# Pacing gathered rows by weight unit and giving half of a depthwise convolution to GpSimd

**Profile.** How to read it: one execution, slowest core, us unless ns; L and a number is a source line. 1 busy time by engine, 2 the same in 40 slices (tenths; PEclk the granted TensorE clock), 3 DMA queues, 4 the chain that set the end, 5 groups by cost and what they waited for, 6 DMA issues and landing times.

```text
span 3669.9 us, 23325 instructions
## 1 busy us (share of the span) xinstructions
PE 2170.4 (59%) x8363; PEld 1372.9 (37%) x8363; DVE 2809.8 (77%) x3528; ACT 266.3 (7%) x597; POOL 972.2 (26%) x1032
## 2 busy tenths in 40 slices
PE   8989988999999688899000265500026550003565
PEld 8988855655555357765000022200012220001221
DVE  2711394678987858766999988899998889998776
ACT  2120101320020000010000000000000000000000
POOL 0000031011222323200333333333333334333332
PEclk9999999999999898999555577755557775556777
DMA  8887896558889999952799999999999999999998
GB/s 284 270 297 241 277 393 257 173 206 294 301 311 407 417 360 416 398 210 69 323 428 427 427 427 428 427 411 427 427 418 427 427 427 416 427 427 428 427 427 342
DMA packets 371602, 1314.54 MB, mean 358 GB/s; under 512 B 20208, under 2 KB 237600, under 8 KB 238624
## 3 DMA queue, kind: packets, MB, share of 16 engines
q0 software_dynamic: 147456, 1073.81, 70.3%
q1 hardware_dynamic: 224032, 239.25, 19.8%
HBM read 1308.79 MB, written 4.19 MB: 358 GB/s over the span
## 4 chain that ended last, share of the span: by engine, by line
PE 45%; DMA 36%; DVE 14%; issue 2%; POOL 1%; ACT 1%; another core or an unknown queue 1%; DVEq 0%; POOLq 0%; SPq 0%; ACTq 0%
PE PS L326 33%; DMA ring<-in_peer_u,idx 17%; DMA ring<-in_peer_v,idx 14%; DVE ring L690 8%; PE PS L543 6%; PE PS L465 4%; DVE PS L701 3%; DMA raw<-in_w_out 2%; DMA raw<-in_w_in 1%; POOL ring L1281 1%; DMA B<-in_x 1%; PE PS L309 1%; DMA raw<-in_peer_w_q 0%; PE PS L368 0%
## 5 line engine op out<-in xcount | busy, mean ns | idle before, releaser
L543 PE MATMUL PS<-ring,O 128*128 128x512 f32 x768 | 557.7, 893 | 1359.8 <-DMA ring<-in_peer_v,idx 1359.8
L690 DVE SCALAR_TENSOR_TENSOR ring<-ring,PS 128x2048 f32<-128x2048 f32 x512 | 1160.5, 2285 | 52.1 <-DMA ring<-in_peer_u,idx 32.7
L701 DVE SCALAR_TENSOR_TENSOR PS<-ring,hact,PS 128x2048 f32<-128x2048 f32 x412 | 970.2, 2355 | 200.6 <-DMA ring<-in_peer_v,idx 144.0
L1281 POOL DMA_INDIRECT ring<-in_peer_u,idx x512 | 491.8, 960 | 1746.1 <-DVE ring L690 1210.5
L543 PEld LDWEIGHTS PS<-ring,O 128*128 128x128 f32 x768 | 213.5, 292 | 1703.3 <-DMA ring<-in_peer_v,idx 1442.2
L1281 POOL DMA_INDIRECT ring<-in_peer_v,idx x512 | 479.4, 936 | 922.0 <-DVE PS L701 427.2
L326 PE MATMUL PS<-B,raw 128*128 128x384 f32 x1856 | 621.3, 494 | 38.1 <-DMA raw<-in_w_in 37.0
L326 PEld LDWEIGHTS PS<-B,raw 128*128 128x128 f32 x1856 | 353.9, 193 | 287.5 <-DMA raw<-in_w_in 39.7
L326 PE MATMUL PS<-ring,raw 128*128 128x128 f32 x2880 | 335.3, 279 | 11.6 <-DMA raw<-in_peer_w_q 5.2
L326 PEld LDWEIGHTS PS<-ring,raw 128*128 128x128 f32 x2880 | 331.5, 196 | 14.1 <-DMA raw<-in_peer_w_q 5.3
L465 PE MATMUL PS<-raw,A 128*128 128x256 f32 x768 | 179.4, 398 | 31.7 <-DMA raw<-in_w_out 20.1
(11 more groups left out here) (217 smaller groups left out, 1190.3 us busy)
## 6 DMA issues: line engine op xcount, KB each, us to landing
raw<-in_w_in SPq DMA_DIRECT2D x116, 1024.0 KB, 6.3
raw<-in_w_out SPq DMA_DIRECT2D x32, 1024.0 KB, 7.9
raw<-in_peer_w_q SPq DMA_DIRECT2D x32, 1024.0 KB, 5.5
raw<-in_w_attn_out SPq DMA_DIRECT2D x16, 1024.0 KB, 6.3
raw<-in_w_conv_out SPq DMA_DIRECT2D x16, 1024.0 KB, 7.9
ring<-in_peer_u,idx POOLq DMA_INDIRECT x512, 14.5
ring<-in_peer_v,idx POOLq DMA_INDIRECT x512, 12.4
A<-in_x SPq DMA_DIRECT2D x3, 1024.0 KB, 9.7
```

Source lines behind the costliest of these rows:

```text
L543: ins = pe.matmul(PS[:, b, :], diag[:, j % DG, :], ring[:, s, b * 512:(b + 1) * 512], start=j == 0, stop=j == HK // VP - 1)
L690: v.scalar_tensor_tensor(out=ring[:, s, :], in0=ring[:, s, :], scalar=1.0, in1=xy, op0=ALU.mult, op1=ALU.mult, accum_out=hid[:, n:n + 1]). ...
L701: v.scalar_tensor_tensor(out=xy, in0=ring[:, s, :], scalar=hact[:, n:n + 1], in1=xy, op0=ALU.mult, op1=ALU.add).then_inc(slot_used[s], 1)
L1281: pool.indirect_dma_start(ring[:, s, :], None, table[0], bass.IndirectOffsetOnAxis(idx[:, m, n:n + 1], 0)).then_inc(gathered[s], 16)
```

**Timings so far.**

- median time, three runs: 3667.11 us
- the profiled execution: 3671.65 us, span 3669.9 us
- TensorE matmul busy: 2170.4 us (59%)
- VectorE busy: 2809.8 us (77%)
- GpSimd busy: 972.2 us (26%)
- mean rate of the transfers: 358 GB/s, 1314.54 MB

**Task.**

```python
a = rmsnorm(h, norm_mix_g); z = a @ w_in          # [512, 2048] @ [2048, 7424]
zc, zq, zk, zv, zg = split(z)
# convolution branch: GLU, causal depthwise convolution of 31 taps over 1024 channels
u = za * sigmoid(zgate)
u = depthwise_conv(u, dw_w) + dw_b                # 31 taps
y_conv = silu(layernorm(u)) @ w_conv_out
y_attn = banded_sink_attention(q, k, v, sinks) @ w_attn_out   # 16 heads, window 128
h = h + (sigmoid(g_conv) * y_conv + sigmoid(g_attn) * y_attn) @ w_out
# experts: 8 heads, top 16 of 16384 each -> 128 rows of u_tab and 128 of v_tab per token
xn = rmsnorm(h, norm_ffn_g)
idx, gates = product_key_top16(xn @ w_q, sub_keys)
hid = einsum("tkd,td->tk", u_tab[idx], xn)
h = h + einsum("tk,tkd->td", gelu(hid) * gates, v_tab[idx])
out = rmsnorm(h, final_norm_g)
```

**Change tried.** Three things change. `until` gets a budget of 2.6 rows per weight unit, of which at most seven (RING) can be saved up; a row is placed only while the budget is above zero. Of the four channel pairs whose convolution VectorE did in the second pass, two (1 and 3) are done by GpSimd, each tap as a product and an addition (2 x 122 instructions over 128x384), six such instructions before each indirect transfer from the row on at which the pair's GLU is done. The top scores (`tops`) get two buffers, so that block 1's choices, made in the last 16 units of the pass, no longer have to wait until block 0's rows of u are through (`passed`), but only until block 0's own choices are placed (`heads_of_0`).

```diff
...
 DG = 4
 HG = 4
-HEAD_STEPS = 14
+ROWS_PER_UNIT = 2.6
+POOL_PAIRS = (1, 3)
+POOL_STEPS = 2 * (4 * TAPS - 2)
+STEPS_PER_ROW = 6
 SLOPES = [float(np.float32(np.power(np.float32(2.0), np.float32(-8.0 * (h + 1) / NQ)))) for h in range(NQ)]
 
...
         cand = sb("cand", [P, TOPK, TOPK])
         cand2 = sb("cand2", [P, TOPK * TOPK])
-        tops = sb("tops", [P, PH, TOPK])
+        tops = sb("tops", [P, 2, PH, TOPK])
         sumv = sb("sumv", [P, TOPK])
         sumi = sb("sumi", [P, TOPK], U32)
...
         g2b = cut(O, 0, D)
         diag = cut(O, D, DG, P)
+        pool_acc, pool_tap = cut(M, 3072, 2, t3), cut(A, 14 * t3, 2, t3)
         gfin, fjunk = cut(A, 0, D), cut(A, D, D)
         g1T, g2T = vecs[:, 0:16], vecs[:, 40:56]
...
                 return g.h[:, bi, :]
 
+            used = 0
+            budget = 0.0
+            upto = 0.0
+
             def u_row(m, n):
+                nonlocal used
+                used += 1
                 s, before = row_slot(m, 0, n)
                 v.wait_ge(gathered[s], 16 * (before + 1))
                 v.scalar_tensor_tensor(out=ring[:, s, :], in0=ring[:, s, :], scalar=1.0, in1=xy, op0=ALU.mult, op1=ALU.mult,
                                        accum_out=hid[:, n:n + 1]).then_inc(slot_used[s], 1)
 
             def v_row(m, n, last):
+                nonlocal used
+                used += 1
                 s, before = row_slot(m, 1, n)
                 v.wait_ge(gathered[s], 16 * (before + 1))
...
             BLOCKED = -1.0
             chosen = 0
-            passed = -1
+            heads_of_0 = 1
             ended = -1
             here = ("q",)
...
             def block_rows(m):
 
-                nonlocal passed, ended
+                nonlocal heads_of_0, ended
                 g, bi = of_block(m)
                 while m == 1 and chosen < 1:
...
                     if m == 0 and h + 1 < PH:
                         choose(0, h + 1)
+                        heads_of_0 = h + 2
                         if h + 1 == PH - 1:
                             gate_shift(0)
...
             def until(t):
 
-                nonlocal turns
+                nonlocal turns, budget, upto
+                budget = min(budget + ROWS_PER_UNIT * (t - upto) / g2.unit_us, float(RING))
+                upto = t
                 while clock < t:
                     turns += 1
-                    if (turns % 5 and step_taps()) or step_rows() or step_taps():
+                    before = used
+                    if (turns % 5 and step_taps()) or (budget > 0 and step_rows()) or step_taps():
+                        budget -= used - before
                         continue
                     break
...
             def conv(g, it):
 
+                base = g.n * (2 * TAPS * 4) + 2 * TAPS * (it // 2 if g.n else it)
                 for n in range(2 * TAPS):
                     k, j = n // 2, n % 2
...
             def all_taps(g, done):
                 for it in range(4):
+                    if g.n and it in POOL_PAIRS:
+                        continue
                     while not done[it]:
                         yield BLOCKED
...
                 c0 = CC * g.n
                 if part == 0:
-                    v.wait_ge(conv_step, (g.n + 1) * (2 * TAPS * 4))
+                    v.wait_ge(conv_step, 2 * TAPS * (6 if g.n else 4))
                     for c in range(1, CC):
                         if c > 1:
...
 
             def products(g, branch, it):
+                if g.n and (branch, it) == (0, 7):
+                    v.wait_ge(pool_conv, POOL_STEPS)
                 for j in range(2):
                     v.wait_ge(free[j], turn[("gate", g.n, branch, it, j)] + 1)
...
 
             def dense(g):
-                nonlocal here, taps, clock, chosen
+                nonlocal here, taps, clock, chosen, upto
                 here = ("q",)
                 us, fast = g.unit_us, g.t / 960 + 0.16
                 glu_ok = [False] * 4
                 taps = all_taps(g, glu_ok)
-                clock = 0.0
+                clock = upto = 0.0
                 if g.n == 0:
                     v.memset(g.uT[:, :, 0:PAD], 0.0).then_inc(halo_done, 1)
...
                         if b == 1:
                             glu_ok[u // 4] = True
+                            used_at[("glu", u // 4)] = used
                     said = visit(g, w)
                     if said is not None and said[0] == "qk":
...
                         while taps is not None:
                             step_taps()
+                        used_at[("norm",)] = used
                         layer_norm(g, 0)
                         clock += 7 * fast
...
                     dense_op(t, 12 * g.nb * 0.29 + 1.4)
                     if g.n:
-                        while passed < 0:
+                        while heads_of_0 < PH:
                             step_rows()
                         choose(1, it)
...
             pool.iota(iota16i, pattern=[[1, TOPK]], base=0, channel_multiplier=0).then_inc(pool_const, 1)
 
+            def conv(at, it):
+
+                n = at
+                for i in range(4 * TAPS - 2):
+                    k, what, j = (0, "first", i) if i < 2 else ((i + 2) // 4, ("mul", "add")[(i - 2) % 4 // 2], i % 2)
+                    t, c = TAPS - 1 - k, 2 * it + j
+                    src, w = g2.uT[:, c, t:t + g2.t], cwT[:, t, c:c + 1]
+                    if i < 2:
+                        pool.wait_ge(glu_done, CC + c + 1)
+                        pool.wait_ge(halo_done, 2)
+                    if n > 1:
+                        pool.wait_ge(pool_conv, n - 1)
+                    if what == "first":
+                        pool.tensor_scalar(pool_acc[:, j, :], src, w, cbT[:, c:c + 1], ALU.mult, ALU.add).then_inc(pool_conv, 1)
+                    elif what == "mul":
+                        pool.tensor_scalar(pool_tap[:, j, :], src, w, None, ALU.mult).then_inc(pool_conv, 1)
+                    else:
+                        pool.tensor_tensor(g2.uT[:, c, 0:g2.t] if k == TAPS - 1 else pool_acc[:, j, :], pool_tap[:, j, :],
+                                           pool_acc[:, j, :], ALU.add).then_inc(pool_conv, 1)
+                    n += 1
+                    yield
+
+            pairs = [(it, conv(i * (4 * TAPS - 2), it)) for i, it in enumerate(POOL_PAIRS)]
             for m in range(TB):
                 for part, table in enumerate((peer_u, peer_v)):
                     for n in range(HK):
+                        for _ in range(STEPS_PER_ROW):
+                            if m == 0 and pairs and part * HK + n > used_at[("glu", pairs[0][0])]:
+                                assert part * HK + n <= used_at[("norm",)]
+                                if next(pairs[0][1], "end") == "end":
+                                    pairs.pop(0)
                         if part == 0 and n % TOPK == 0:
                             pool.wait_ge(idx_ready, PH * m + n // TOPK + 1)
                         s, before = row_slot(m, part, n)

...
```

More of the change, by code:

```diff
@@ L258, in build @@
         glu_done, conv_step, halo_done = sem("glu_done"), sem("conv_step"), sem("halo_done")
+        pool_conv = sem("pool_conv")
         sum_step, mu_done, centred, squared, sq_used, var_done, lnstd_done, ln_step, silu_done = (
@@ L548, in build @@
         asides = {}
+        used_at = {}
         @block.vector
@@ L648, in choose @@
                 heads.did(v.max_index(sumi[:, 8:16], sumv[:, 8:16], cand2[:, :]))
-                heads.did(v.tensor_copy(tops[:, h, :], sumv[:, :]))
+                heads.did(v.tensor_copy(tops[:, m % 2, h, :], sumv[:, :]))
                 heads.wait()
@@ L667, in gate_shift @@
             def gate_shift(m):
-                gate_steps.did(v.tensor_copy(rs[:, 0, :], tops[:, :, 0]))
+                top = tops[:, m % 2, :, :]
+                gate_steps.did(v.tensor_copy(rs[:, 0, :], top[:, :, 0]))
                 gate_steps.wait()
-                v.tensor_tensor(tops[:, :, :], tops[:, :, :], rs[:, 0, :].unsqueeze(2).to_broadcast([P, PH, TOPK]),
-                                ALU.subtract).then_inc(sub_ready, 1)
+                v.tensor_tensor(top, top, rs[:, 0, :].unsqueeze(2).to_broadcast([P, PH, TOPK]), ALU.subtract)\
+                 .then_inc(sub_ready, 1)
             def gate_norm(m):
                 v.wait_ge(gexp_done, m + 1)
-                gate_steps.did(v.tensor_reduce(rs[:, 0, :], tops[:, :, :], AX.X, ALU.add))
+                gate_steps.did(v.tensor_reduce(rs[:, 0, :], tops[:, m % 2, :, :], AX.X, ALU.add))
                 gate_steps.wait()
@@ L678, in gate_norm @@
                 gate_steps.wait()
-                v.tensor_tensor(gates[:, :].rearrange("p (h k) -> p h k", h=PH), tops[:, :, :],
+                v.tensor_tensor(gates[:, :].rearrange("p (h k) -> p h k", h=PH), tops[:, m % 2, :, :],
                                 rs[:, 1, :].unsqueeze(2).to_broadcast([P, PH, TOPK]), ALU.mult).then_inc(gate_step, 1)
@@ L769, in block_rows @@
```

(9 more changed lines are left out.)

**Outcome.** Run time went up by 4.0%.

The kernel takes 3814.17 us (median of four runs, 3813.02 to 3817.97) where it took 3667.74 us beside it: 146.4 us more, a ratio of 1.040 with a 95% interval of 1.0382 to 1.0418. The forecast was 3701 us.

What follows compares the result with a forecast made beforehand. The prediction took TensorE's weight units to bound the second pass and row transfers to bound the kernel from 1780 us on. It summed 3667 - 90 (weights in time) + 119 (rows left over) + 5 (GpSimd stall) = 3701 us, 80% range 3632 to 3755.

Steps and rivals of the forecast that it cites:

- Every row not moved under the pass is paid at the end: After the second pass, transfers bind the kernel, so each row left over costs 2.505 us there.
- 40 to 55 rows are left over, 119 us: At the second pass's end 215 to 230 rows are issued, 40 to 55 fewer: 100 to 138 us, taken as 119.
- 208 to 223 rows placed under the pass: Second pass: seven rows after ten units, then 2.6 for each of 83 units, at most 223, fewer during attention.
- the queries take hardly any row: In the queries, ranking and choosing fill each pair of units in the model, 20.74 us of 20.74, leaving hardly a place.
- Weights in time give back 90 us: Second pass: 55 us of TensorE idle from 1217 to 1563 us, 20 for matmuls at full clock, 15 idle before.
- GpSimd holds rows up by 5 us, as seven slots cover most: In the second pass GpSimd's 244 instructions delay issues, stalling the kernel only 5 us because the seven-slot ring covers most.
- VectorE is relieved of 76 us, which brings nothing: In the second pass VectorE loses 124 taps at 0.613 us, 76 us, without gain because it doesn't bound the pass.

Runs made afterwards that it cites:

- the budget alone: The change with all four channel pairs convolved by VectorE again and the budget of 2.6 rows per unit kept: 3746.45 us beside 3672.48.
- budget alone with caps of seven and twelve: All taps on VectorE with the budget kept, at most seven rows saved up (3746.45 us) or 12 (3724.79 us beside 3671.33 for the kernel before).

**Why the prediction missed, though its direction was right.**

The kernel became 146 us slower (3667.7 to 3814.2 us). The main cause is that the budget leaves 69 rows of block 0 (1 MB transfers, each used by VectorE) undone when the second pass over the weights ends: 830 rows are issued after its last matmul instead of 761, and at 2.505 us each they cost 173 us in a stretch that the transfers bind. To this GpSimd's arithmetic adds 71 us inside the pass, and weights that arrive in time give back 103 us: 173 + 71 - 103 = 141 us, the growth between the two profiled executions.

Two terms of the forecast's sum failed. The stall from GpSimd's arithmetic was put at 5 us and was 71, and the rows left over were put at 119 us and were 173. That the sign came out right rests on the mechanism of the rows left over, which held.

- *Every row not moved under the pass is paid at the end.* Right. With the budget alone 76 more rows were left, and the kernel took 3746.5 us beside 3672.5: 190 us for the rows, less 115.5 us by which the pass ended earlier, is 75 us, and 74 were measured. Over six kernels this account is within 6 us.
- *40 to 55 rows are left over, 119 us.* This step failed in size: it was 69 rows and 173 us. The estimate counted on 208 to 223 rows placed under the pass, where 2.6 in every unit would give 223; 187 were placed. In the GLU units, where the attention is, VectorE's modelled clock left places for 22 rows and not 42, a loss of 20 where the estimate allowed at most 15 for everything. And the two branches lose another 16: credit is added only when `until`, the function that places rows, is called, once in three units there, which earns 7.8 rows, and the cap keeps seven, so that 109 rows were placed in 48 units and not 125. That the queries take hardly any row held (7). A slip worked the other way, by luck: the estimate compared with the 270 rows issued by 1780 us, but the pass before ended at 1739.6 us with 263 issued. With 263 its own count would have given 33 to 48 rows, further from the 69.
- *Weights in time give back 90 us.* Nearly right: 103 us with GpSimd's arithmetic left out and 115.5 us with the budget alone. Of the 103, 74 are less idle time of TensorE and 29 less time for its matmuls (70 and 20 were forecast). In the changed kernel TensorE idles 13 us instead of 67 from 1217 to 1563 us, and the mean clock is 0.97 and 1.00 in the two windows where it was 0.89 and 0.91, behind shorter waits.
- *GpSimd holds rows up by 5 us, as seven slots cover most.* Wrong, and by more than any other term: 71 us at the pass's end, and 73 between the medians with and without its arithmetic (3814.2 and 3741.5; 77 if each is taken against the kernel before as measured beside it). Six instructions of 1.2 us ((162.1 + 118.4 + 3.9) / 240) and an issue of 1.1 us put rows 8.2 us apart, and from 667 to 1007 us GpSimd is busy for 331 of 340 us with that. It also starts with hardly a lead: it had waited up to 68.7 us for the GLU, one row ahead of those that VectorE had used, so the ring wasn't seven rows ahead when the 41 slow rows began. VectorE then waits 55.6 us for transfers in that window, and from 600 to 1030 us TensorE waits 38.1 us for VectorE's gate products. Of the 71 us, 57 are idle time of TensorE, and 14 are matmuls that take longer: its mean clock is 0.93 from 667 to 1007 us, and 1.00 without GpSimd's arithmetic.
- *VectorE is relieved of 76 us, which brings nothing.* The second half is right: with the budget kept and nobody doing GpSimd's taps, VectorE had 124 taps less than with the budget alone, and the pass ended 12.3 us later, not earlier, with seven rows more under it. The first half isn't. 232 taps took 128.2 us, 0.553 us each, as the spans of taps that follow one another overlap, so 124 taps are worth 69 us and not 76. And the 116 that stay take 121.2 us, 1102 ns each instead of 613, as long as GpSimd computes beside them. With GpSimd's arithmetic left out they take 615 ns. The "GPSIMD Engine Reference" of the Trainium skill, section "Specifications", says that GpSimd's SBUF interface is shared with VectorE and contended by VectorE instructions with two inputs in SBUF. The trace agrees: the taps read two SBUF inputs and nearly double, while the rows of u, with one input in PSUM, keep 2280 ns. The same page's section "Engine selection" advises VectorE for elementwise work and puts GpSimd at about half its speed for two inputs. Here GpSimd's addition alone, 1035 ns, takes longer than VectorE's whole tap, and as GpSimd needs two instructions for a tap, it costs 1356 + 1035 = 2391 ns there and 613 on VectorE, a factor of 3.9.
- That slowing isn't what costs the 71 us, though: with VectorE's taps left out altogether the kernel still took 3793.2 us, 21 less, of which up to 16 can be GpSimd's own instructions running faster. The held rows are the cost. Whether the late start or the spacing of 8.2 us weighs more in it stays open.

**What to carry to other kernels.**

When a bound stretch follows one with slack, count the work left over at the border, in instructions placed and not in a nominal rate: here a rate of 2.6 per unit became 2.1 and 2.4, because credit was collected in lumps and cut by a cap. And price a unit of that work on both sides of the border. A row cost 2.505 us at the end, but only 1.1 to 1.6 us under the pass (budget alone with caps of seven and twelve, and the kernel before), so the weights' waits were worth bearing and every row held back lost time.

An engine that issues transfers between its computations spaces them by the sum of both, and a ring hides this only for as many slots as it is ahead when the slow part starts. Moving half of an engine's work to a neighbour can leave its busy time where it was: VectorE's taps took 128.2 us, and half of them 121.2 us with GpSimd computing beside them.

**What the runs showed that was not expected.**

- The product, with one tensor input and a scalar per partition, took GpSimd longer (1356 ns, and 1248 with VectorE's taps left out) than the addition of two tensors (1035 and 1006) over the same 128x384. Spans on GpSimd are rough in these profiles; the 1.2 us on average is surer than its split. The "GPSIMD Engine Reference" of the Trainium skill, section "Engine selection", has one-input work at roughly line rate; for this form the measurement decides otherwise, as 384 elements took 1248 ns even with VectorE's taps left out, and VectorE does a whole tap in 613 ns.
- GpSimd's share of the convolution lengthens the pass more without the budget (119.7 us against the kernel before) than with it (70.8 us against the same kernel without its arithmetic). Without the budget TensorE waits 54.3 us for the weights of `w_in`, where it was 37.0 before, and 66.5 us for VectorE's gate products, where it is 38.1 with the budget; the cause of the difference wasn't isolated.
- Another VectorE instruction is hit as well: softmax's product over 128x1024 went from 1225 to 1805 ns in the window from 667 to 1007 us. In the two other kernels in which GpSimd computed, it took 1351 ns (no budget) and 1295 ns (VectorE's taps left out).
